# Row sums of three feed-forward stages closed by halves before their last pairs

## What was changed

In ffn.0.1, ffn.1.0 and ffn.1.1 the sums of the first half of the columns are closed with pair 17 and those of the second half with pair 18. VectorE multiplies each closed sum by the gate row into `arena` (`take_rows`, four ops) and adds it to ALPHA times X (`add_rows`, four ops). The down units of the remaining pairs (18 to 21 in the first half, 19 to 21 in the second) are multiplied in place by the gate row before they are split (`fold_down`, seven half units), and TensorE opens new sums over them. At the end `gated` falls away, and `added` takes the sum straight from PSUM. ScalarE puts the gate row in order after pair 16 in place of 18, and TensorE's loop over pairs ends earlier, with the last pairs written out.

```diff
--- before.py
+++ after.py
@@ -208,6 +208,8 @@
 
 
 
+FOLDED_FROM = (18, 19)
+FOLDED_STAGES = ("ffn.0.1", "ffn.1.0", "ffn.1.1")
 COLUMNS = [("final_norm", KT)]
 for _l in range(DEPTH):
     COLUMNS += [(f"ada_b.{_l}", 48), (f"norm_mix.{_l}", KT), (f"norm_ffn.{_l}", KT), (f"q_norm.{_l}", 1),
@@ -588,6 +590,8 @@
     base_ready = sem("base_ready")
     base_turned = sem("base_turned")
     first_tokens = sem("first_tokens")
+    down_folded = sem("down_folded")
+    rows_taken = sem("rows_taken")
     local_mean = sem("local_mean")
     chunk_added = sem("chunk_added")
     spread_ready = sem("spread_ready")
@@ -611,6 +615,14 @@
 
         first = 6 if n == 1 else PAIR_BANKS[n % 2]
         return bank[:, first:first + 2, :]
+
+    def down_unit(j):
+
+        return 2 + 3 * j + 2 if j < FF_TILES - 1 else 3 * FF_TILES - 1
+
+    FOLDED_HALVES = {key: n for n, key in enumerate(
+        (name, down_unit(j), half) for name in FOLDED_STAGES for j in range(min(FOLDED_FROM), FF_TILES)
+        for half in range(2) if j >= FOLDED_FROM[half])}
 
     SLOTS = 4
     BATCHES = T // BATCH
@@ -898,6 +910,8 @@
                 if half == 0:
                     act.wait_ge(raw_ready[q % 4], 16 * (q // 4 + 1) + 4 * per * i)
                 n = 2 * s + half
+                if (st.name, k, half) in FOLDED_HALVES:
+                    act.wait_ge(down_folded, FOLDED_HALVES[st.name, k, half] + 1)
                 act.wait_ge(halves_free, n + 1 + 2 * per * i)
                 act.activation(wh[:, n % 4, :], raw[:, q % 4, HALF * half:HALF * (half + 1)],
                                ACT.Copy).then_inc(hi_ready, 1)
@@ -1462,11 +1476,11 @@
         take_table(ACT.Sqrt)
         product(stages["na_o"], None, 1, then=stages["ffn.0.1"], both=True)
         boundary(0)
-        pairs(stages["ffn.0.1"], 2, ACT.Silu, {18: lambda: order_gate(1)}, then=stages["ffn.1.0"], opened=True)
+        pairs(stages["ffn.0.1"], 2, ACT.Silu, {16: lambda: order_gate(1)}, then=stages["ffn.1.0"], opened=True)
         take_table(ACT.Sqrt)
         hi(stages["ffn.1.0"], 1)
         boundary(1)
-        pairs(stages["ffn.1.0"], 2, ACT.Silu, {18: lambda: order_gate(2)}, then=stages["conv_in"], opened=True)
+        pairs(stages["ffn.1.0"], 2, ACT.Silu, {16: lambda: order_gate(2)}, then=stages["conv_in"], opened=True)
         take_table(ACT.Sqrt)
         hi(stages["conv_in"], 1)
         boundary(2)
@@ -1485,7 +1499,7 @@
         operand((KT - 1,), modul, pair=conv_pair)
         product(co, None, 2, KT, then=stages["ffn.1.1"], both=True)
         boundary(3)
-        pairs(stages["ffn.1.1"], 2, ACT.Silu, {18: lambda: order_gate(4)}, opened=True)
+        pairs(stages["ffn.1.1"], 2, ACT.Silu, {16: lambda: order_gate(4)}, opened=True)
         take_table(ACT.Sqrt)
         token_statistics(4)
 
@@ -1601,6 +1615,28 @@
                                          X[:, bass.ds(k, 1), :], MUL, ADD).then_inc(group_free, 1)
             return evacuate
 
+        taken_at, added_at = {}, {}
+
+        def take_rows(st, half):
+
+            closed = down_unit(FOLDED_FROM[half] - 1)
+            dve.wait_ge(gate_ready, BOUNDARIES.index(st.name) + 1)
+            dve.wait_ge(halves_free, SLOTS + 2 * (st.s + closed) + half + 1)
+            for tt in range(TT):
+                c = CHUNKS.index((tt, half))
+                tt_op(A(GATED + HALF * c, HALF), banks[2 * tt + half][:, :], gate_row(half), MUL).then_inc(rows_taken, 1)
+                taken_at[st.name, c] = seen("rows_taken")
+
+        def add_rows(st, half):
+
+            n = BOUNDARIES.index(st.name)
+            for tt in range(TT):
+                c = CHUNKS.index((tt, half))
+                dve.wait_ge(rows_taken, taken_at[st.name, c])
+                dve.wait_ge(base_ready, len(CHUNKS) * n)
+                step(dve.scalar_tensor_tensor(tokens_of(c), tokens_of(c), ALPHA, A(GATED + HALF * c, HALF), MUL, ADD))
+                added_at[st.name, c] = steps.n
+
         def pairs(st, nin, combine, hooks=None, then=None, opened=False, before_acc=None):
             count = FF_TILES
             body = 4
@@ -1612,7 +1648,22 @@
             def first(j, i, body):
                 lo(st, nin + j * per, i, body * per)
                 sums(j)
+                if j < FF_TILES - 1:
+                    fold_down(j)
                 lo(st, nin + j * per + 1, i, body * per)
+                for half in range(2):
+                    if st.name in FOLDED_STAGES and j == FOLDED_FROM[half]:
+                        take_rows(st, half)
+
+            def fold_down(j):
+
+                for half in range(2):
+                    if (st.name, down_unit(j), half) in FOLDED_HALVES:
+                        q = place[st.name, down_unit(j)]
+                        part = raw[:, q % 4, HALF * half:HALF * (half + 1)]
+                        dve.wait_ge(raw_ready[q % 4], 16 * (q // 4 + 1))
+                        dve.wait_ge(gate_ready, BOUNDARIES.index(st.name) + 1)
+                        tt_op(part, part, gate_row(half), MUL).then_inc(down_folded, 1)
 
             def sums(j):
 
@@ -1647,6 +1698,11 @@
 
             def last(j, i, body):
                 lo(st, min(nin + j * per + nin, count * per - 1), i, body * per)
+                for half in range(2):
+                    if st.name in FOLDED_STAGES and j == FOLDED_FROM[half]:
+                        add_rows(st, half)
+                if j == FF_TILES - 2:
+                    fold_down(j + 1)
 
             if not opened:
                 lo(st, 1)
@@ -2544,6 +2600,7 @@
         def token_sums_closed(st, n):
 
             base_scale = ALPHA if n else 1.0
+            folded_down = st.name in FOLDED_STAGES
             at = {}
 
             def gated(c):
@@ -2560,9 +2617,18 @@
 
                 tt, half = CHUNKS[c]
                 base = tokens_of(c) if n else banks[4 + 2 * tt + half][:, :]
-                dve.wait_ge(dve_step, at["gated", c])
-                total = dve.scalar_tensor_tensor(tokens_of(c), base, base_scale, A(GATED + HALF * c, HALF), MUL, ADD,
-                                                 accum_out=stat(TOTAL + c))
+                if folded_down:
+                    if tt == 0:
+                        dve.wait_ge(first_tokens, 2 * n + half + 1)
+                    else:
+                        sum_closed(dve, st, half)
+                    dve.wait_ge(dve_step, added_at[st.name, c])
+                    total = dve.scalar_tensor_tensor(tokens_of(c), base, 1.0, banks[2 * tt + half][:, :], MUL, ADD,
+                                                     accum_out=stat(TOTAL + c))
+                else:
+                    dve.wait_ge(dve_step, at["gated", c])
+                    total = dve.scalar_tensor_tensor(tokens_of(c), base, base_scale, A(GATED + HALF * c, HALF), MUL, ADD,
+                                                     accum_out=stat(TOTAL + c))
                 if c < TT:
                     step(total)
                     at["added", c] = steps.n
@@ -2580,16 +2646,19 @@
             dve.wait_ge(gate_ready, n + 1)
             if n:
                 dve.wait_ge(base_ready, len(CHUNKS) * n)
-            gated(0)
-            gated(1)
+            if not folded_down:
+                gated(0)
+                gated(1)
             if n == 0:
                 dve.wait_ge(base_turned, 1)
             added(0)
             added(1)
             mean(0)
-            gated(2)
+            if not folded_down:
+                gated(2)
             mean(1)
-            gated(3)
+            if not folded_down:
+                gated(3)
             added(2)
             added(3)
             mean(2)
@@ -2903,14 +2972,20 @@
         def token_rows(st, k, i, per, j, first, final, by_tokens=False):
 
             for half in range(2):
+                begun, closed = first, final
+                if st.name in FOLDED_STAGES:
+                    closed = final or k == down_unit(FOLDED_FROM[half] - 1)
+                    if k == down_unit(FOLDED_FROM[half]):
+                        pe.wait_ge(rows_taken, 4 * FOLDED_STAGES.index(st.name) + 2 * half + 2)
+                        begun = True
                 n = 2 * (st.s + k) + half
                 pe.wait_ge(lo_ready, n + 1 + 2 * per * i)
                 for tt in range(TT):
                     out = banks[2 * tt + half][:, :]
                     high, low = AH[:, j, tt * P:(tt + 1) * P], AL[:, j, tt * P:(tt + 1) * P]
-                    pe.matmul(out, high, wh[:, n % 4, :], start=first, stop=False)
+                    pe.matmul(out, high, wh[:, n % 4, :], start=begun, stop=False)
                     pe.matmul(out, high, wl[:, n % 4, :], start=False, stop=False)
-                    last = pe.matmul(out, low, wh[:, n % 4, :], start=False, stop=final)
+                    last = pe.matmul(out, low, wh[:, n % 4, :], start=False, stop=closed)
                     if final and by_tokens and tt == 0:
                         last.then_inc(first_tokens, 1)
```

(2 more changed lines are left out.)

## What the kernel has to compute

```python
DN_ALPHA = (2.0 * DEPTH) ** 0.25

def post_norm_update(x, y, gate, res_w, g, b):
    return layer_norm(DN_ALPHA * x + res_w * gate * y, g, b)

def swiglu_ffn(h, w_in, w_out):
    a, u = jnp.split(h @ w_in, 2, axis=-1)
    return (jax.nn.silu(a) * u) @ w_out            # D 1024, D_FF 2816

def half_step_ffn(x, shift, scale, gate, w_in, w_out, g, b):
    y = swiglu_ffn(modulate_2(x, shift, scale), w_in, w_out)
    return post_norm_update(x, y, gate, 0.5, g, b)
```

## The kernel as it stood

| | before |
|---|---|
| median of 3 runs | 3419.95 us (3419.45 to 3420.12) |
| the profiled execution | 3420.06 us, span 3418.3 us |
| TensorE matmul busy | 3371.3 us (99%) |
| VectorE busy | 2956.4 us (86%) |
| ScalarE busy | 2090.3 us (61%) |
| chain that ended last | PE 86%, DVE 8%, DMA 2%, ACT 2%, issue 2% |
| granted TensorE clock | 0.997 |

### Profiler output for the unedited kernel

How to read it: one execution, slowest core, us unless ns; L and a number is a source line. 1 busy time by engine, 2 the same in 40 slices (tenths; PEclk the granted TensorE clock), 3 DMA queues, 4 the chain that set the end, 5 groups by cost and what they waited for, 6 DMA issues and landing times.

```text
span 3418.3 us, 63012 instructions
## 1 busy us (share of the span) xinstructions
PE 3371.3 (99%) x21598; PEld 3026.2 (89%) x21598; DVE 2956.4 (86%) x6356; ACT 2090.3 (61%) x4401; POOL 208.6 (6%) x373
## 2 busy tenths in 40 slices
PE   9999999999999999999999999999999999999998
PEld 6989999988888988999998888999988788889887
DVE  7886989989998887999998988898887888889877
ACT  5554569975555664559985556545554755556555
POOL 0000111100000000111110000000001000000000
PEclk9999999999999999999999999999999999999999
DMA  8677766678886748776668777787776188786674
GB/s 324 200 240 233 227 218 193 192 261 289 278 294 212 264 166 271 221 230 195 193 222 274 265 269 246 241 274 230 249 229 217 57 281 269 238 269 220 206 238 153
DMA packets 250728, 798.99 MB, mean 234 GB/s; under 512 B 31472, under 2 KB 64240, under 8 KB 250368
## 3 DMA queue, kind: packets, MB, share of 16 engines
q1 hardware_dynamic: 230832, 738.82, 66.0%
q0 software_dynamic: 19664, 57.37, 4.9%
HBM read 759.87 MB, written 36.20 MB: 233 GB/s over the span
## 4 chain that ended last, share of the span: by engine, by line
PE 86%; DVE 8%; DMA 2%; ACT 2%; issue 2%; SPq 0%; DVEq 0%; ACTq 0%
PE bank L2796 12%; PE bank L2798 11%; PE bank L2797 11%; PE bank L2818 9%; PE bank L2911 9%; PE bank L2912 8%; PE bank L2913 8%; PE bank L2819 5%; DVE wl L1512 2%; PE bank L3204 2%; PE bank L2821 1%; DMA raw<-stream 1%; ACT wh L902 1%; PE bank L3187 1%; PE bank L3055 1%
## 5 line engine op out<-in xcount | busy, mean ns | idle before, releaser
L902 ACT ACTIVATE wh<-raw 128x512 fp32r<-128x512 f32 x1916 | 1164.7, 629 | 795.6 <-PE bank L2913 339.4
L1512 DVE TENSOR_TENSOR wl<-raw,wh 128x512 fp32r<-128x512 f32 x1900 | 1257.3, 688 | 317.3 <-ACT wh L902 309.5
L2796 PE MATMUL bank<-XHL,wh 128*128 128x256 f32 x3104 | 887.9, 286 | 9.0 <-DVE wl L1512 4.0
L2798 PE MATMUL bank<-XHL,wl 128*128 128x256 f32 x3104 | 878.1, 283 | 0.0
L2797 PE MATMUL bank<-XHL,wh 128*128 128x256 f32 x3104 | 877.7, 283 | 0.0
L2796 PEld LDWEIGHTS bank<-XHL,wh 128*128 128x128 f32 x3104 | 593.0, 191 | 21.9 <-issue 5.4
L2797 PEld LDWEIGHTS bank<-XHL,wh 128*128 128x128 f32 x3104 | 593.6, 191 | 0.9
L2798 PEld LDWEIGHTS bank<-XHL,wl 128*128 128x128 f32 x3104 | 593.5, 191 | 0.0
L2911 PE MATMUL bank<-wh,AH 128*128 128x512 f32 x1464 | 574.0, 392 | 3.4 <-DVE wl L1512 0.9
L2912 PE MATMUL bank<-wl,AH 128*128 128x512 f32 x1464 | 570.6, 390 | 0.0
L2913 PE MATMUL bank<-wh,AL 128*128 128x512 f32 x1464 | 570.2, 389 | 0.0
(11 more groups left out here) (354 smaller groups left out, 4830.9 us busy)
## 6 DMA issues: line engine op xcount, KB each, us to landing
raw<-stream SPq DMA_DIRECT2D x1316, 512.0 KB, 4.5
side<-h_spill SPq DMA_DIRECT2D x256, 128.0 KB, 4.5
h_spill<-side POOLq DMA_DIRECT2D x252, 128.0 KB, 3.8
arena<-stream SPq DMA_DIRECT2D x24, 512.0 KB, 15.1
arena<-norm_rows POOLq DMA_DIRECT2D x40, 128.0 KB, 4.8
arena<-rpb POOLq DMA_DIRECT2D x16, 256.0 KB, 4.9
arena<-gate_spill POOLq DMA_DIRECT2D x10, 256.0 KB, 5.0
X<-x_t SPq DMA_DIRECT2D x2, 512.0 KB, 5.5
```

The source lines that it names most:

```text
L902: act.activation(wh[:, n % 4, :], raw[:, q % 4, HALF * half:HALF * (half + 1)], ACT.Copy).then_inc(hi_ready, 1)
L1512: tt_op(wl[:, n % 4, :], raw[:, q % 4, HALF * half:HALF * (half + 1)], wh[:, n % 4, :].bitcast(F32), SUB).then_inc(lo_ready, 1)
L2796: pe.matmul(out, wh[:, n % 4, a:b], moving_h, start=start, stop=False, skip_group_check=check)
L2798: return pe.matmul(out, wl[:, n % 4, a:b], moving_h, start=False, stop=stop, skip_group_check=check)
```

## Forecast, written ahead of the run

TensorE was taken to set the pace inside a feed-forward stage, VectorE the path from last pair to layer norm. 2 x (6 - 0.6) + (0.8 - 2.3) = about +9 us, 3429 us; predicted 3428.5 us, range 3420 to 3433.

## Measured

About level: a run takes 0.38% more time than it did.

The changed kernel takes 3434.35 us (median of 6 runs, 3432.65 to 3437.28), the kernel before beside it 3420.41 us (3419.45 to 3422.07): ratio 1.0038, 95% interval 1.0028 to 1.0049. It is slower by 13.9 us. The profiled execution took 3432.66 us with a span of 3430.9 us, 12.6 us above the span of before.

A forecast was written before the change was run, and what follows sets the result against it.

The forecast's parts named there:

- the wait for the raw unit: VectorE in pairs 18 to 20: the forecast gave no term for it, counting only 15 added ops, 9.2 us per stage.
- The bound: Inside a feed-forward stage TensorE sets the pace, 8.35 us a pair; from the last pair to the layer norm, VectorE.
- The slip in the two stages with folds: ffn.0.1 and ffn.1.0: 9.2 us added to VectorE, some 3 us idle, so the last pair's second sum slips about 6 us.
- TensorE's lead hides none of the slip: End of ffn.0.1 and ffn.1.0: the lead hides nothing of the 6 us, since the last down unit needs that chain.
- The gain at the inner boundaries: Ends of ffn.0.1 and ffn.1.0: about 0.6 us each, as ScalarE first rounds a half of the next stage.
- The end of the kernel: ffn.1.1: second sum slips 0.8 us, shorter end gains 2.3 us, as the variance also waited behind another VectorE op.
- The sum: Whole kernel: two fold stages' slips less boundary gains, plus ffn.1.1's slip less its end gain, about +9 us.
- The other side that the prediction named: All stages: lead and idle time absorb nearly all added ops, every end gives 2.3 us: 3413 us; faster by over 0.2%: 0.07.

## Looking back

### Why the prediction was right in its direction and too small in its size

Predicted were 3428.5 us, range 3420 to 3433; measured were 3434.35 us. The main cause of the loss: in ffn.0.1 and ffn.1.0 the change gives VectorE 8.2 us more work between the first remainders of pair 18 and the last pair's sums, where folds (products for the conditioning vectors) had left it 3.3 us of waiting, and holds it up there once more, 1.9 and 1.7 us, for a raw unit, a block of weights whose transfer has not landed. The last pair's second sum (that of its up part, from which the last down unit's operand is made) slips by 6.8 and 6.6 us (8.2 + 1.9 - 3.3 = 6.8 in ffn.0.1), TensorE waits for it, and the end of the stage gives back only 0.6 us in ffn.1.0 and costs another 0.9 us in ffn.0.1. With the folds of those three pairs run earlier, and nothing else changed, the loss against the same kernel without the change fell from 13.9 to 3.4 us; with the change in ffn.1.1 alone there was none (a ratio of 0.9996). Two steps of the prediction failed: it put the wait for the raw unit at nothing, and it counted a gain of 0.6 us at the end of ffn.0.1.

- The bound. The prediction had TensorE setting the pace inside a stage and VectorE holding the path from the last pair on. The traces agree: the changed ffn.1.1 keeps TensorE busy for all of the 26.82 us from pair 18 to the second sum, and in the two other stages it is VectorE that fills the stretch, 29.64 of 32.10 us.
- The slip in the two stages with folds, predicted at 6 us each (9.2 us of work less some 3 us idle), measured 6.8 and 6.6 us. Two errors, of opposite sign, lie in it, so that its nearness to 6 is in part luck. 15 operations at 0.61 us were taken for 9.2 us; VectorE's busy time rose by 8.2 us (21.42 to 29.64). And a term was left out, the step that failed: the gate product (`fold_down`, the down unit's columns times the gate row) asks for the raw down unit 1.9 and 1.7 us before it lands, and everything behind it in program order stands still. With the product moved behind work that was ready, 1.2 and 1.1 us came back; with the eight row operations left out, the waits grew to 2.3 and 4.6 us, and the kernel stayed at a ratio of 1.0022 to the kernel before. The Trainium skill, "PSUM — Partial Sum Buffer", section "Engine vs sequencer instructions", calls VectorE's queue strictly first in, first out. The trace agrees: remainders stood behind the gate product's wait of 1.91 us.
- That TensorE's lead hides none of the slip. It held: the wait ahead of the last down unit grew from 0.29 to 2.32 us, with 3.3 us of waits in the pairs before it.
- The gain at the inner boundaries, predicted at 0.6 us each, because ScalarE must first round a half of the next stage. In ffn.1.0 it was 0.6 us (9.71 to 9.13 us from second sum to variance). In ffn.0.1 the step failed: it became a loss of 0.9 us (9.71 to 10.62), as after the wait of 2.32 us TensorE ran matmuls of the last down unit 0.43 us apart in place of 0.23, with a mean granted clock of 0.62 in that stretch, and the unit took 4.35 us in place of 2.85. The forecast had not let the stall reach the clock. The Trainium skill, "TensorE: Matmul & The Clock Gate", section "HAM oscillation — how this bites in real kernels", tells of TensorE falling back to the lower clock when it waits for data, in an example of longer waits, for transfers. The trace agrees in ffn.0.1, where it fell behind a shorter wait, for VectorE; in ffn.1.0 a wait of 2.33 us was followed by matmuls at full clock.
- The end of the kernel, predicted as a slip of 0.8 us and a gain of 2.3 us, -1.5 us net, as the variance there had also waited behind another VectorE op. Measured: 26.19 to 26.82 us from pair 18 to the second sum, a slip of 0.6 us; 10.56 to 8.34 us behind it, a gain of 2.2 us, of which 0.7 us is a shorter wait of the variance behind that op (0.95 us after the last square before, 0.27 us now); and -1.9 us for the stage, the rest of it ahead of pair 18. The 0.8 us did not follow from the figures given with it: 9.2 us of work less 7.7 us idle leave 1.5 us, and less the 1.55 us that the sum had waited for ScalarE, nothing.
- The sum, predicted +9 us (9.3 by its terms; the forecast of 3428.5 us lies a little below that without a reason given); the profiled execution shows +12.6 us. The 3.3 us between are 1.4 us of slip, 1.5 us of the boundary at the lower clock, 0.3 us in the untouched stage and 0.6 us ahead of pair 18 in the two stages, less 0.4 us at the end. The median lies 1.7 us above the profiled execution, which at 3432.66 us is among the fastest; the changed kernel's runs spread over 4.6 us, and why was not settled.
- The other side that the prediction named, with idle time and lead taking in nearly all added operations, is what happened in ffn.1.1, where 8.7 us were idle, and in no other stage.

### What to carry to other kernels

Work moved off the end of a stage on an in-order engine is paid for where it lands: add up that engine's idle time in just those pairs, since 8 us all but vanished (0.6 us) beside 8.7 us of idle time and cost 6.8 us, 1.9 us of them a new wait, beside 3.3. An operation that needs a loaded unit earlier than anything did before brings a wait with it that no count of operations shows, and the engine's whole queue stands behind it. Before pricing the gain of a shorter end, follow the next limit there: taking four of VectorE's eight large operations off the boundary gave 0.6 us where ScalarE first had the next stage's weights to round, and 2.2 us where it had not.

### What the runs showed of the hardware that was not expected

At the ends of ffn.0.1 and ffn.1.0 TensorE's clock fell in the trace of three kernels, each with two stalls ahead of a last down unit, and each time behind one of the two (mean granted clock in the 4.5 us behind the stall 0.62 where it fell, 1.00 where it did not): with the change as made, 2.32 us (fell) and 2.33 us (did not); with the gate product of the down units later in VectorE's order, 2.54 (did not) and 2.55 (fell); with the eight row operations left out, 2.32 (did not) and 2.66 (fell). The time from the last pair's second sum to the variance tells the cost: 10.6 to 10.7 us where it fell, 9.1 us where it did not, some 1.5 us. Where the stall was 0.27 or 1.02 us (gate product left out; folds of the last pairs moved earlier) it did not fall. So the length of the stall alone does not decide it in this range; what does was not settled. A stall of 2.3 us cost 3.8 us where the clock fell.

Two 128x512 fp32 operations in a row on VectorE took 1.28 to 1.29 us, one alone 0.68 to 0.69 us, alike for the product of a closed sum in PSUM with the gate row and for two weight remainders in SBUF.
